# Differential attention on Trainium2: the meta keys' output product in one rounded product of stacked high and low parts

## The chip, the cores and the metric

The program runs on one core of a Trainium2 chip. The metric is the device time of one execution, in microseconds, as the median of several runs. Five engines work side by side, each through its own queue in order, and wait for one another by semaphores: TensorE (PE, with its weight loads PEld), VectorE (DVE), ScalarE (ACT), GpSimd (POOL) and SyncE (SP), which issues the transfers from HBM.

## What is computed

Two blocks of two layers each, in fp32, over 256 tokens of width 1024. The second block sets 16 meta tokens ahead of the 256, so it works on 272 tokens. The change lies in the first layer of the second block, its differential attention with 8 heads (head size 64 for the two maps, 128 for the values):

```python
q = _rms_norm(q.reshape(bsz, t, A_HEADS, 2, A_HD), qk_norm[0])
k = _rms_norm(k.reshape(bsz, t, A_HEADS, 2, A_HD), qk_norm[1])
v = v.reshape(bsz, t, A_HEADS, A_VD)
def block(qb, qpos):
    logits = jnp.einsum("bqhmd,bkhmd->bmhqk", qb, k) * scale + bias
    p = jax.nn.softmax(jnp.where(visible, logits, NEG_INF), axis=-1)
    pd = p[:, 0] - lam_full * p[:, 1]
    return jnp.einsum("bhqk,bkhe->bqhe", pd, v)
o = _rms_norm(o, subln) * (1.0 - lambda_init)
```

The last product of a head sums over three groups of keys: the 16 meta keys, and two tiles of 128 keys.

## The kernel before

Activations stand with the feature on the partitions. Every weight product is taken in three fp32r products, high by high, high by low and low by high, where the high part of a value is its rounding to fp32r and the low part the rest (lines 1991 to 1993). ACT makes the high parts of weights (w_hi), DVE and POOL the low parts (w_lo).

The mixer of the differential attention (diff_mixer on ACT, DVE and PE, and diff_steps on PE) runs a software pipeline by hand: in pass i PE makes the three parts (q, k, v) of head i, the logits of head h = i - 1 and the outputs of head b = i - 2. PE's order in a pass is: part 0, sums of squares of head i - 1 (L2292, L2293), part 1, the turns of the probabilities of head i - 2 (turn_probs, L2031), the first half of part 2, the logits (L2308), the turns of the values (turn_values, L2031), the outputs (L2328 to L2330), the second half of part 2, the sums for the output's norm (L2334). After pass 7 PE fills the gaps of the last two heads with early pieces of the next projection.

What stands on the other engines in a pass, in order:

- DVE: scaling of q and k (L1628), y_lo of head b - 1 (L1634), part 0 out of PSUM (L1513), w_lo of the next chunk's first tile (L1436), al = logits + bias (L1657), its maxima anm (L1659), part 1, asq_lo (L1672), the reciprocals ars (L1675), the difference of the two maps apd (L1678, L1681), part 2, the normed output oy (L1692). In pass 7 two parts and a larger piece of w_lo (L1397) stand ahead of al.
- ACT: the norm's factors in bank (L1051, L1052), y_hi (L1030), w_hi of the first tile (L1026), the copies of the turned probabilities apt (L1061, two tiles of keys) and apt0 (L1062, the 16 meta keys), w_hi of the other two tiles (L1026), osq (L1072), the turned values avn (L1077, L1078), squares asq (L1045), asq_hi (L1082), the exponentials al (L1087), the output norm's oln (L1091, L1092). In pass 7 no w_hi stands ahead of apt.
- POOL: w_lo of the other two tiles (L593, two operations), as soon as ACT's second w_hi is there. Ahead of the first pass it clears apt0 and the first third of avn (L749, L750).

The weights of the next heads are loaded a pass ahead. The trace gives apt0 the name apt.

The output product of the 16 meta keys uses all 128 rows: the 112 rows that hold no key are zero. It is an fp32 product, as the other two are. The last lines of a head's turns and its outputs read:

```python
turn(bank[0:META, 4, 0:META], apd[0:META, COL_M], META)
mm(bank[:, 5, 0:TOK], lhsT=avn[:, 0, :], rhs=apt0[:, :], start=True, stop=False)
```

## Time and profile before

| what | value |
|---|---|
| runs (3) | 1660.28, 1660.80, 1660.84 us, median 1660.8 |
| profiled execution | 1661.17 us, its span 1659.4 us |
| mixer of the differential attention | about 810 to 930 us of the span |

The span is the time from the first to the last instruction of the profiled execution; 1.8 us of that execution lie around it. A row of the timeline gives start, duration, engine, line, operation, output<-inputs and shapes, and in brackets the engine's idle time before it with what ended it. Equal instructions that follow each other are merged, with their count and the time from the first one's start to the last one's end. The duration of an instruction includes its tail, which overlaps the next one's start, so that the cost of an instruction in a row is the distance between starts. In the chain of waits a piece's length is what it adds to the chain.

### The profile page before, as it was taken

The page shows a single profiled execution, that of the slowest core. Times are in us where ns is not written, and L with a number is a line of the kernel's source. Part 1 is how long each engine was busy: PE and PEld are TensorE (multiplying, and loading weights), DVE is VectorE, ACT ScalarE, POOL GpSimd, SP SyncE. Part 2 cuts the span into 40 slices and gives each one's busy share as a digit, 9 for nine tenths or more (in the row PEclk, how much of TensorE's full clock was granted, in tenths as well). Part 3 has the DMA queues.
Part 4 walks back from the last instruction along what each step waited for, and adds up shares of the span by engine and source line. Part 5 has one row for each costly group of instructions (what it writes and reads, how often), then busy time and mean ns, then how long its engine had stood idle before and what let it go on. Part 6 is the DMA issues. An engine that isn't in the chain of part 4 may idle for free.

```text
span 1659.4 us, 32149 instructions
## 1 busy us (share of the span) xinstructions
PE 1646.9 (99%) x11850; PEld 1547.7 (93%) x11850; DVE 1034.4 (62%) x1376; ACT 904.3 (54%) x1391; POOL 625.1 (38%) x494
## 2 busy tenths in 40 slices
PE   9999999999999999999999999999999999999999
PEld 8998888999888899999999999999999998898887
DVE  6786656656766656545567755455554559786654
ACT  7356654455665554443477654444445347766642
POOL 6124444354343543333332233333333526334320
PEclk9999999999999999999999999999999999999999
DMA  8568877553877756666544565666656732466673
GB/s 238 158 169 248 240 198 195 153 140 103 232 223 212 190 161 182 173 180 175 152 120 111 140 190 175 179 179 178 181 173 175 188 94 67 132 190 188 179 198 106
DMA packets 540288, 284.83 MB, mean 172 GB/s; under 512 B 12665, under 2 KB 534512, under 8 KB 540208
## 3 DMA queue, kind: packets, MB, share of 16 engines
q1 hardware_dynamic: 539296, 282.37, 61.4%
q0 software_dynamic: 848, 1.33, 0.4%
q8 instruction: 55, 0.90, 0.2%
q14 instruction: 25, 0.20, 0.0%
q10 hardware_dynamic: 64, 0.02, 0.0%
HBM read 281.29 MB, written 5.53 MB: 173 GB/s over the span
## 4 chain that ended last, share of the span: by engine, by line
PE 91%; ACT 3%; DVE 2%; POOL 2%; DMA 1%; issue 1%; SPq 0%; POOLq 0%; ACTq 0%; DVEq 0%
PE bank L1991 17%; PE bank L1993 17%; PE bank L1992 17%; PE bank L2695 14%; PE bank L2697 7%; PE bank L2721 7%; PE bank L2732 3%; PE bank L2031 2%; PE bank L2004 1%; PE bank L2007 1%; PE bank L2003 1%; POOL act_both L700 1%; PE bank L2308 0%; ACT w_hi L1269 0%; PE bank L2736 0%
## 5 line engine op out<-in xcount | busy, mean ns | idle before, releaser
L1991 PE MATMUL bank<-xg_both,w_hi 128*128 128x272 f32 (+1 forms) x1490 | 433.6, 291 | 0.0
L1993 PE MATMUL bank<-xg_both,w_lo 128*128 128x272 f32 (+1 forms) x1490 | 429.3, 288 | 0.0
L1992 PE MATMUL bank<-xg_both,w_hi 128*128 128x272 f32 (+1 forms) x1490 | 427.3, 287 | 0.0
L2695 PE MATMUL bank<-xg_both,w_hi 128*128 128x512 f32 x1056 | 365.4, 393 | 0.0
L698 POOL TENSOR_TENSOR pair<-pair 128x256 f32<-128x256 f32 (+1 forms) x132 | 169.2, 1282 | 384.9 <-ACT pair L1274 384.9
L2697 PE MATMUL bank<-xg_both,w_lo 128*128 128x256 f32 x1014 | 284.4, 280 | 0.0
L1991 PEld LDWEIGHTS bank<-xg_both,w_hi 128*128 128x128 f32 x1490 | 280.5, 188 | 2.1 <-POOL w_lo L593 0.4
L1992 PEld LDWEIGHTS bank<-xg_both,w_hi 128*128 128x128 f32 x1490 | 280.8, 188 | 0.4
L1993 PEld LDWEIGHTS bank<-xg_both,w_lo 128*128 128x128 f32 x1490 | 280.5, 188 | 0.0
L840 ACT ACTIVATE w_hi<-raw 128x2816 fp32r<-128x2816 f32 (+3 forms) x71 | 165.1, 2325 | 193.3 <-PE bank L1993 102.4
L1403 DVE TENSOR_TENSOR w_lo<-raw,w_hi 128x1024 fp32r<-128x1024 f32 x132 | 162.2, 1228 | 163.8 <-ACT w_hi L850 163.8
L1397 DVE TENSOR_TENSOR w_lo<-raw,w_hi 128x2816 fp32r<-128x2816 f32 (+3 forms) x68 | 196.7, 2892 | 98.9 <-ACT w_hi L840 93.6
L2695 PEld LDWEIGHTS bank<-xg_both,w_hi 128*128 128x128 f32 x1056 | 197.8, 188 | 44.7
L635 POOL TENSOR_TENSOR ssq<-ssq,sq 128x272 f32<-128x272 f32 (+1 forms) x56 | 121.4, 2168 | 218.4 <-ACT sq L869 208.7
L2697 PEld LDWEIGHTS bank<-xg_both,w_lo 128*128 128x128 f32 x1014 | 190.5, 188 | 0.1
L2721 PE MATMUL bank<-act_both,w_hi 128*128 128x512 f32 x528 | 178.8, 395 | 3.7 <-POOL act_both L700 3.7
L857 ACT ACTIVATE w_hi<-raw 128x1024 fp32r<-128x1024 f32 x132 | 139.2, 1055 | 75.1 <-PE bank L1993 71.1
L700 POOL TENSOR_TENSOR act_both<-pair,act_both 128x256 f32 (+1 forms) x132 | 130.6, 990 | 104.2 <-ACT act_both L1278 104.2
L1409 DVE TENSOR_TENSOR w_lo<-raw,w_hi 128x1024 fp32r<-128x1024 f32 x131 | 159.8, 1220 | 11.2 <-ACT w_hi L857 11.1
L850 ACT ACTIVATE w_hi<-raw 128x1024 fp32r<-128x1024 f32 x132 | 139.3, 1055 | 31.8 <-PE bank L2697 18.9
L593 POOL TENSOR_TENSOR w_lo<-raw,w_hi 128x1024 fp32r<-128x1024 f32 (+3 forms) x28 | 84.6, 3032 | 136.3 <-ACT w_hi L840 58.2
L1991 PE MATMUL bank<-act_both,w_hi 128*128 128x272 f32 x462 | 133.1, 288 | 0.0
(413 smaller groups left out, 3172.6 us busy)
## 6 DMA issues: line engine op xcount, KB each, us to landing
raw<-in_ffn_wi SPq DMA_DIRECT2D x176, 512.0 KB, 3.9
raw<-in_ffn_wo SPq DMA_DIRECT2D x32, 1408.0 KB, 7.0
raw<-in_w_gate SPq DMA_DIRECT2D x44, 512.0 KB, 4.7
raw<-in_w_up SPq DMA_DIRECT2D x44, 512.0 KB, 4.1
raw<-in_w_down SPq DMA_DIRECT2D x16, 1408.0 KB, 7.0
raw<-in_a_w_in SPq DMA_DIRECT2D x24, 512.0 KB, 5.3
raw<-in_a_in SPq DMA_DIRECT2D x20, 512.0 KB, 6.1
raw<-in_w_o SPq DMA_DIRECT2D x16, 512.0 KB, 5.0
```

The source lines that it names most:

```text
L698: gp.tensor_tensor(up, gate, up, ALU.mult).then_inc(act_full, 1)
L700: gp.tensor_tensor(tile(f.lo, c, f.act_cols), up, tile(f.hi, c, f.act_cols).bitcast(F32), ALU.subtract).then_inc(act_ready, 1)
L840: act.activation(w_hi[slot][:, 0:stage.size], raw[slot][:, 0:stage.size], ACT.Copy).then_inc(head_ready, 1)
L1397: v.tensor_tensor(w_lo[slot][:, 0:n], raw[slot][:, 0:n], w_hi[slot][:, 0:n].bitcast(F32), ALU.subtract).then_inc(rest_ready, 1)
L1403: v.tensor_tensor(w_lo[slot][:, GATE], raw[slot][:, GATE], w_hi[slot][:, GATE].bitcast(F32), ALU.subtract).then_inc(gate_rest, 1)
L1409: v.tensor_tensor(w_lo[slot][:, UP], raw[slot][:, UP], w_hi[slot][:, UP].bitcast(F32), ALU.subtract).then_inc(rest_ready, 1)
L1991: mm(to, lhsT=w_hi[slot][:, w], rhs=hi[:, k, cols], start=start and i == 0, stop=False)
L1992: mm(to, lhsT=w_hi[slot][:, w], rhs=lo[:, k, cols], start=False, stop=False)
L1993: ins = mm(to, lhsT=w_lo[slot][:, w], rhs=hi[:, k, cols], start=False, stop=stop and i == len(order) - 1)
L2695: mm(to.rearrange("p (a b) -> p a b", a=2), lhsT=w_hi[slot][:, w], rhs=xg_both[:, :, k, f.cols], start=k == 0, stop=False)
L2697: ins = mm(to[:, 0:n], lhsT=w_lo[slot][:, w], rhs=xg_hi[:, k, f.cols], start=False, stop=k == KT - 1)
L2721: mm(to.rearrange("p (a b) -> p a b", a=2), lhsT=w, rhs=f.both[:, :, k, f.act_cols], start=start, stop=False)
```

## The change

The output product over the 16 meta keys becomes one fp32r product. Its operands apt0 and avn0 are now fp32r tiles of their own, zero but for three groups of 16 rows, at rows 0, 32 and 64 (STACK): for the probabilities high, low, high, and for the values high, high, low. ACT writes the high parts into the first group; DVE writes the other two from the first and from PSUM (low_probs and low_values). ACT's copy of apt0 goes ahead of that of apt. The semaphore a_pt now counts three steps a head (ACT twice, DVE), a_v two. The 16x16 turn takes all 128 rows. POOL clears a piece of apt and casts it to the two new tiles.

```diff
--- before.py
+++ after.py
@@ -53,6 +53,7 @@
 COL_A, COL_B, COL_M = slice(0, KEYS_A), slice(KEYS_A, KEYS_A + TOK), slice(KEYS_A + TOK, KEYS_A + TOK + META)
 LOG = KEYS_A + TOK + META
 LOGB = KEYS_A + TOK
+STACK = [slice(32 * r, 32 * r + META) for r in range(3)]
 KEY_TILES = (slice(0, META), QA, QB)
 
 
@@ -172,10 +173,10 @@
             gate2, up2 = pair2[:, 0, :, :], pair2[:, 1, :, :]
         with ExitStack() as ph:
             aqkv = sb("aqkv", [P, 2, 3, TOK], F32, ph)
-            asq, avn = sb("asq", [P, 2, TOK], F32, ph), sb("avn", [P, 3, P], F32, ph)
+            asq, avn = sb("asq", [P, 2, TOK], F32, ph), sb("avn", [P, 2, P], F32, ph)
             al, apd = sb("al", [P, 2, LOG], F32, ph), sb("apd", [P, LOG], F32, ph)
             anm, asm, ars = (sb(n, [P, 3, 2], F32, ph) for n in ("anm", "asm", "ars"))
-            apt, apt0 = sb("apt", [P, 384], F32, ph), sb("apt0", [P, TOK], F32, ph)
+            apt, apt0, avn0 = sb("apt", [P, 384], F32, ph), sb("apt0", [P, TOK], F32R, ph), sb("avn0", [P, P], F32R, ph)
             osq, oln, oy = (sb(n, [P, TOK], F32, ph) for n in ("osq", "oln", "oy"))
             asq_hi, asq_lo = (sb(n, [P, 2, TOK], F32R, ph) for n in ("asq_hi", "asq_lo"))
             halves_r = sb("halves_r", [P, P], F32R, ph)
@@ -746,8 +747,9 @@
             feed_forward(ffns[2])
             gp.wait_ge(weights_used, st["diff"].first)
             gp.tensor_copy(halves_r[:, :], halves[:, :])
-            gp.memset(apt0[:, :], 0.0)
-            gp.memset(avn[:, 0, :], 0.0).then_inc(padded, 1)
+            settle(gp.memset(apt[:, 0:TOK], 0.0))
+            gp.tensor_copy(apt0[:, :], apt[:, 0:TOK])
+            gp.tensor_copy(avn0[:, :], apt[:, 0:P]).then_inc(padded, 1)
             for c in range(2, 8):
                 g, n = st["diff"].first + c, KT * P
                 gp.wait_ge(rest_ready, g)
@@ -1058,8 +1060,8 @@
                         tiles_head(i + 1, slice(0, KT * P), diff_head)
                     if b >= 0:
                         act.wait_ge(a_turned, b + 1)
-                        act.activation(apt[:, :], bank[:, 3, 0:384], ACT.Copy)
-                        act.activation(apt0[0:META, :], bank[0:META, 4, 0:TOK], ACT.Copy).then_inc(a_pt, 1)
+                        act.activation(apt0[STACK[0], :], bank[0:META, 4, 0:TOK], ACT.Copy).then_inc(a_pt, 1)
+                        act.activation(apt[:, :], bank[:, 3, 0:384], ACT.Copy).then_inc(a_pt, 1)
                     if i == 8:
                         head_of_output(b - 1)
                         output_tile_head(1, head_ready)
@@ -1074,8 +1076,8 @@
                         act.wait_ge(a_vt, h + 1)
                         if not h:
                             act.wait_ge(padded, 1)
-                        act.activation(avn[0:META, 0, :], bank[0:META, 4, 0:P], ACT.Copy)
-                        act.activation(avn[:, 1:3, :], bank[:, 4, P:3 * P].rearrange("p (a b) -> p a b", b=P), ACT.Copy).then_inc(a_v, 1)
+                        act.activation(avn0[STACK[0], :], bank[0:META, 4, 0:P], ACT.Copy)
+                        act.activation(avn[:, :, :], bank[:, 4, P:3 * P].rearrange("p (a b) -> p a b", b=P), ACT.Copy).then_inc(a_v, 1)
                     if i < 7:
                         squares(i)
                         act.wait_ge(a_sq, i + 1)
@@ -1633,6 +1635,18 @@
                     v.wait_ge(y_hi_ready, 2 * KT + b + 1)
                     v.tensor_tensor(y_lo[:, b, :], oy[:, :], y_hi[:, b, :].bitcast(F32), ALU.subtract).then_inc(y_ready, 1)
 
+                def low_probs(b):
+
+                    v.wait_ge(a_pt, 3 * b + 1)
+                    v.tensor_tensor(apt0[STACK[1], :], bank[0:META, 4, 0:TOK], apt0[STACK[0], :].bitcast(F32), ALU.subtract)
+                    v.tensor_copy(apt0[STACK[2], :], apt0[STACK[0], :]).then_inc(a_pt, 1)
+
+                def low_values(h):
+
+                    v.wait_ge(a_v, 2 * h + 1)
+                    v.tensor_copy(avn0[STACK[1], :], avn0[STACK[0], :])
+                    v.tensor_tensor(avn0[STACK[2], :], bank[0:META, 4, 0:P], avn0[STACK[0], :].bitcast(F32), ALU.subtract).then_inc(a_v, 1)
+
                 for i in range(10):
                     h, b = i - 1, i - 2
 
@@ -1642,6 +1656,8 @@
 
                     if 0 <= h < 7:
                         scale_queries_and_keys(h)
+                    if b >= 0:
+                        low_probs(b)
                     if b > 0 and i != 8:
                         rest_of_output(b - 1)
                     take_part(0)
@@ -1671,6 +1687,7 @@
                         v.wait_ge(a_sq_hi, i + 1)
                         v.tensor_tensor(asq_lo[:, :, :], asq[:, :, :], asq_hi[:, :, :].bitcast(F32), ALU.subtract).then_inc(a_sq_lo, 1)
                     if 0 <= h < 8:
+                        low_values(h)
                         v.wait_ge(a_exp, h + 1)
                         settle(v.reciprocal(ars[:, :, :], asm[:, :, :]))
                         settle(v.tensor_scalar(ars[:, :, 1], ars[:, :, 1], lam[:, 0:1], None, ALU.mult))
@@ -2296,7 +2313,7 @@
                 def turn_values():
                     pe.wait_ge(drained, st["diff"].first + h + 1)
                     if h:
-                        pe.wait_ge(a_pt, h)
+                        pe.wait_ge(a_pt, 3 * h)
                     for t, keys in enumerate(KEY_TILES):
                         ins = turn(bank[0:width(keys), 4, t * P:(t + 1) * P], aqkv[:, q, 2, keys])
                     ins.then_inc(a_vt, 1)
@@ -2311,23 +2328,23 @@
 
                 def turn_probs():
                     pe.wait_ge(a_pd, h + 1)
-                    pe.wait_ge(a_v, h + 1)
+                    pe.wait_ge(a_v, 2 * (h + 1))
                     if h:
                         pe.wait_ge(a_orms, h)
                     for i, c in enumerate((META, KEYS_A + META, KEYS_A + META + P)):
                         turn(bank[:, 3, i * P:(i + 1) * P], apd[:, c:c + P])
-                    turn(bank[0:META, 4, 0:META], apd[0:META, COL_M], META)
+                    turn(bank[0:META, 4, 0:P], apd[:, COL_M])
                     for i, c in enumerate((0, KEYS_A)):
                         ins = turn(bank[0:META, 4, META + i * P:META + (i + 1) * P], apd[:, c:c + META])
                     ins.then_inc(a_turned, 1)
 
                 def outputs():
-                    pe.wait_ge(a_pt, h + 1)
+                    pe.wait_ge(a_pt, 3 * (h + 1))
                     if h:
                         pe.wait_ge(a_oy, h)
-                    mm(bank[:, 5, 0:TOK], lhsT=avn[:, 0, :], rhs=apt0[:, :], start=True, stop=False)
-                    mm(bank[:, 5, META:TOK], lhsT=avn[:, 1, :], rhs=apt[:, 0:SEQ], start=False, stop=False)
-                    mm(bank[:, 5, META + P:TOK], lhsT=avn[:, 2, :], rhs=apt[:, SEQ:384], start=False, stop=True).then_inc(a_o, 1)
+                    mm(bank[:, 5, 0:TOK], lhsT=avn0[:, :], rhs=apt0[:, :], start=True, stop=False)
+                    mm(bank[:, 5, META:TOK], lhsT=avn[:, 0, :], rhs=apt[:, 0:SEQ], start=False, stop=False)
+                    mm(bank[:, 5, META + P:TOK], lhsT=avn[:, 1, :], rhs=apt[:, SEQ:384], start=False, stop=True).then_inc(a_o, 1)
 
                 def out_sums():
                     pe.wait_ge(a_osq, h + 1)
```

VectorE, in the passes with heads h = 1 to 5, from the scaling of q and k to al; before:

```order
L1628 SCALAR_TENSOR_TENSOR aqkv<-aqkv,small,bank 128x272 [waits a_rms]
L1628 SCALAR_TENSOR_TENSOR aqkv<-aqkv,small,bank 128x272
L1634 TENSOR_TENSOR y_lo<-oy,y_hi 128x272 [waits y_hi_ready]
L1513 TENSOR_TENSOR aqkv<-bank,rstd 128x272 [waits parts]
L1436 TENSOR_TENSOR w_lo<-raw,w_hi 128x1024 [waits diff_head]
L1657 TENSOR_TENSOR al<-bank,bias 128x864 [waits a_logits]
```

and now (apt is here apt0):

```order
L1630 SCALAR_TENSOR_TENSOR aqkv<-aqkv,small,bank 128x272 [waits a_rms]
L1630 SCALAR_TENSOR_TENSOR aqkv<-aqkv,small,bank 128x272
L1641 TENSOR_TENSOR apt<-bank,apt 16x272 [waits a_pt]
L1642 COPY apt<-apt 16x272
L1636 TENSOR_TENSOR y_lo<-oy,y_hi 128x272 [waits y_hi_ready]
L1515 TENSOR_TENSOR aqkv<-bank,rstd 128x272 [waits parts]
L1438 TENSOR_TENSOR w_lo<-raw,w_hi 128x1024 [waits diff_head]
L1673 TENSOR_TENSOR al<-bank,bias 128x864 [waits a_logits]
```

The two new instructions wait for ACT's copy, and all that follows on VectorE stands behind them.

ScalarE, around the copies of the turned probabilities in the same passes; before:

```order
L1030 ACTIVATE y_hi<-oy 128x272 [waits a_oy]
L1026 ACTIVATE w_hi<-raw 128x1024 [waits weights_used,landed0]
L1061 ACTIVATE apt<-bank 128x384 [waits a_turned]
L1062 ACTIVATE apt<-bank 16x272
L1026 ACTIVATE w_hi<-raw 128x2048 [waits weights_used,landed0]
```

and now:

```order
L1032 ACTIVATE y_hi<-oy 128x272 [waits a_oy]
L1028 ACTIVATE w_hi<-raw 128x1024 [waits weights_used,landed0]
L1063 ACTIVATE apt<-bank 16x272 [waits a_turned]
L1064 ACTIVATE apt<-bank 128x384
L1028 ACTIVATE w_hi<-raw 128x2048 [waits weights_used,landed0]
```

The 16-row copy has changed places with the large one; what is ahead of the two and what is behind them stayed.

TensorE, the six turns of the probabilities; before:

```order
L2031 MATMUL bank<-ident,apd 128x128 x2
L2031 MATMUL bank<-ident,apd 16x16
L2031 MATMUL bank<-ident,apd 16x128 x2
L1991 MATMUL bank<-xg_both,w_hi 128x272 [waits drained]
```

and now:

```order
L2048 MATMUL bank<-ident,apd 128x128 x2
L2048 MATMUL bank<-ident,apd 16x128 x3
L2008 MATMUL bank<-xg_both,w_hi 128x272 [waits drained]
```

The 16x16 turn is a third turn of 128 rows to 16 columns; nothing else moved.

## Rows read from the trace of the kernel before

**Rows 1.** The page, busy time of each engine over the span.
```profile
PE 1646.9 (99%) x11850; PEld 1547.7 (93%) x11850; DVE 1034.4 (62%) x1376; ACT 904.3 (54%) x1391; POOL 625.1 (38%) x494
```
**Rows 2.** Timeline of PE over one pass (i = 3) and the next start.
```profile
847.36 0.92 PE L2031 MATMUL bank<-ident,apd 128*128 128x128 f32 x6
...
848.50 0.28 PE L1991 MATMUL bank<-xg_both,w_hi 128*128 128x272 f32 x1
848.87 0.29 PE L1991 MATMUL bank<-xg_both,w_hi 128*128 128x272 f32 x1
...
850.75 0.50 PE L2031 MATMUL bank<-ident,aqkv 128*16 128x128 f32 x3
851.08 0.62 PE L2328 MATMUL bank<-apt,avn 128*128 128x272 f32 x2
851.54 0.59 PE L2329 MATMUL bank<-apt,avn 128*128 128x256 f32 x2
...
860.71 0.92 PE L2031 MATMUL bank<-ident,apd 128*128 128x128 f32 x6
```
**Rows 3.** The six turns: the chain of waits, and PE's weight loads in the timeline.
```profile
847.52 0.75 PE bank L2031 x6
...
847.78 0.21 PEld L2031 LDWEIGHTS bank<-ident,apd 16*16 16x16 f32 x3 [0.17 <-issue]
```
**Rows 4.** Timeline of DVE in the same pass.
```profile
847.58 0.43 DVE L1634 TENSOR_TENSOR y_lo<-oy,y_hi 128x272 fp32r<-128x272 f32 x1
847.93 0.43 DVE L1513 TENSOR_TENSOR aqkv<-bank,rstd 128x272 f32<-128x272 f32 x1
848.29 1.22 DVE L1436 TENSOR_TENSOR w_lo<-raw,w_hi 128x1024 fp32r<-128x1024 f32 x1
850.87 1.06 DVE L1657 TENSOR_TENSOR al<-bank,bias 128x864 f32<-128x864 f32 x1 [1.35 <-PE bank L2308]
...
854.97 1.36 DVE L1672 TENSOR_TENSOR asq_lo<-asq,asq_hi 128x544 fp32r<-128x544 f32 x1 [1.49 <-ACT asq_hi L1082]
857.29 0.19 DVE L1675 RECIPROCAL ars<-asm 128x6 f32<-128x6 f32 x1 [0.95 <-ACT al L1087]
```
**Rows 5.** Timeline of ACT in the same pass.
```profile
846.88 0.43 ACT L1030 ACTIVATE y_hi<-oy 128x272 fp32r<-128x272 f32 x1 [0.93 <-DVE oy L1692]
847.22 1.04 ACT L1026 ACTIVATE w_hi<-raw 128x1024 fp32r<-128x1024 f32 x1
848.31 0.49 ACT L1061 ACTIVATE apt<-bank 128x384 f32<-128x384 f32 x1
848.70 0.37 ACT L1062 ACTIVATE apt<-bank 16x272 f32<-16x272 f32 x1
```
**Rows 6.** Groups of DVE by shape, 805 to 930 us: busy us, mean ns, idle before.
```profile
L1678 DVE TENSOR_SCALAR apd<-al,ars 128x272 f32<-128x272 f32 x8 | 2.8, 356 | 0.0
```
**Rows 7.** Timeline of POOL in the same pass.
```profile
851.01 4.74 POOL L593 TENSOR_TENSOR w_lo<-raw,w_hi 128x1024 fp32r<-128x1024 f32 x2 [8.62 <-ACT w_hi L1026]
```
**Rows 8.** Timeline of DVE, ACT and PE in pass 7 and behind it.
```profile
901.22 0.90 DVE L1628 SCALAR_TENSOR_TENSOR aqkv<-aqkv,small,bank 128x272 f32<-128x272 f32 x2 [0.94 <-ACT bank L1052]
905.29 1.05 DVE L1657 TENSOR_TENSOR al<-bank,bias 128x864 f32<-128x864 f32 x1
907.57 0.41 ACT L1087 ACTIVATE al<-al,anm 128x144 f32<-128x144 f32 x1 [0.94 <-DVE anm L1659]
911.34 0.93 DVE L1681 SCALAR_TENSOR_TENSOR apd<-al,ars,apd 128x144 f32<-128x144 f32 x3
912.32 0.97 PE L2031 MATMUL bank<-ident,apd 128*128 128x128 f32 x6
914.38 1.06 DVE L1657 TENSOR_TENSOR al<-bank,bias 128x864 f32<-128x864 f32 x1 [0.53 <-PE bank L2308]
921.43 0.98 PE L2031 MATMUL bank<-ident,apd 128*128 128x128 f32 x6 [0.58 <-DVE apd L1681]
923.25 0.72 PE L2328 MATMUL bank<-apt,avn 128*128 128x272 f32 x2
```

## The prediction

> **What bounds the kernel now.** I read the page first, then the waits and the timeline of the differential-attention stage (805 to 930 us), engine by engine. TensorE (PE) is busy for 99% of the span [rows 1], and in the stage it runs without a pause: one pass over a head lasts 860.71 - 847.36 = 13.35 us [rows 2]. So PE's own work sets the pace there, and time taken off PE counts only as long as the other two engines keep up. How far they are from PE's pace is the question of this case.
>
> DVE and ACT form a second chain beside PE, once round per pass: DVE's oy releases ACT's y_hi (L1030), behind it stand ACT's w_hi (L1026) and apt copies [rows 5]; the y_lo, a part, w_lo and al follow on DVE [rows 4], then ACT's squares and exponentials, then apd and oy on DVE. In this ring DVE now waits for PE at one point: 1.35 us before al (L1657) [rows 4]. As rows that stand back to back overlap by 0.08 us (y_lo takes 0.43, its follower starts 0.35 after it), the room is about 1.42 us. ACT has none at the copy in question: apt starts at 848.31, right behind w_hi, which ends at 848.26 [rows 5]. The other idle times of the ring are waits inside it, not room.
>
> **The change on PE.** The first output product, L2328, is fp32 and issues two instructions: it holds PE from 851.08 to 851.54, 0.46 us. An fp32r product of the same 272 columns holds it for a third of 848.87 - 848.50, 0.125 us [rows 2]. Saved: 0.34 us per head. The stacked rows add no time there, since the product used all 128 rows before as well. The 16x16 turn stands among six: in the chain they take 0.75 us, and PE's weight load pauses before it [rows 3]. Three turns that all use 128 rows take 851.08 - 850.75 = 0.33 us [rows 2], so six would take 0.66. Saved: 0.09 us per head. The Trainium skill (TensorE: Matmul & The Clock Gate, "Measured speedup vs the span model") says that a weight load overlaps matmuls in flight only when the row group differs; by it the wider turn would lose an overlap and save nothing. The pause in the row says the reverse, and I go by the row; by the rule the forecast would be 0.1 us later, the one such saving that still counts below.
>
> All eight heads together: 8 x 0.43 = 3.4 us, if PE stayed the limit.
>
> **The change on DVE and ACT.** POOL swaps two memsets for a memset and two casts some 15 us before the first use: nothing. low_values puts two small operations before the reciprocal (L1675), which waits 0.95 us for ACT [rows 4]; two operations on 16x128 cost at most 0.6: covered by the exponentials. Its new semaphore count holds up turn_probs on PE only if it came later than apd, and it stands ahead of it on the same queue.
>
> low_probs is not covered. It waits for ACT's copy apt0, which waits for y_hi and w_hi on ACT, and behind it on DVE wait y_lo, the part, w_lo and al. Start of the copy 848.31, its length 0.37, 0.04 to hand over, 0.35 for the subtraction (as y_lo to its follower), 0.27 for the copy: DVE reaches y_lo at 849.34 in place of 847.58, 1.76 us later [rows 4, 5]. PE's turn_values and outputs now wait for the pair as well; it is through at 849.42, and they start at 850.75 and 851.08 [rows 2], so that wait costs nothing. The 0.27 is my choice: a one-input operation on 272 columns is busy for 356 ns [rows 6], less the same overlap of 0.08; the other bound is a two-input one, 0.35. The rows differ little between 16 and 128 partitions (ACT's 16x272 copy still takes 0.37), so I make no discount for 16.
>
> Of 1.76 the room takes 1.42. The rest, 0.34 us, is pushed into al, the exponentials, apd, oy, y_hi, and so into the start of the next copy: it adds up. The pass is then 13.35 + 0.34 = 13.7 us, and it is DVE and ACT's, with PE waiting. PE's saving does not help, since nothing in this ring waits for PE any more. That happens in four passes (head 2 to 5): +1.36. The first pass, where there is no y_hi ahead of the copy, I take as even.
>
> **The end of the stage.** In the pass with al of head 6 there is no idle time before al (905.29), and ACT's exponentials wait for it by 0.94 [rows 8]. DVE's scaling ahead of the pair waits 0.94 us for ACT and so comes late with the rest, and ACT has no w_hi ahead of its copy there; so only the two operations themselves count: +0.62, to 1.98. The apd of that head ends at 911.34 + 0.93 = 912.27, and PE's turns start at 912.32 [rows 8]: no room at all. So PE, which by its savings would come earlier, stands still for about 2 us or more. For head 7, al has 0.53 + 0.08 us of room [rows 8] against 0.62: +0.0, to 2.0. Its turns were already waited for by 0.58 us (921.43), and the outputs then came 923.25 - 921.43 = 1.82 later [rows 8]. Now this stretch is 1.82 - 0.09 (turn) - 0.39 (apt behind apt0, not before it) + 0.04 + 0.35 + 0.36 (both new operations, to the end) = 2.09: +0.27. The shorter product takes back 0.34. Sum: 1.98 + 0.02 + 0.27 - 0.34 = **+1.9 us**. After the stage PE is busy throughout, so the difference reaches the end.
>
> The profiled execution took 1661.17 us, so 1663.1; the median of the runs is 0.37 less, 1660.8, and my forecast is **1662.7 us**. That is 0.11%; I call anything within 0.2% (3.3 us), about what a measurement of this kernel tells from no change, the same. Bounds of the two operations: with the copy at 0.35, six more times 0.08, +0.5; with both at 0.25, nearest to the 16-column rows, -0.7. So 1662.0 to 1663.2.
>
> **Rivals.**
> (a) The cover holds in the four passes: if the pieces of the ring overlap more than I add up, PE keeps the pace, 4 x 0.43 = 1.7 us early, but the last two heads still wait as worked out: by the time of head 7's outputs +0.62 + 0.27 - 0.34 and the 0.3 that the ring is late at head 5. About -0.9: 1659.9. For it: the shortfall is only 0.34 of 1.76. Against it: apt stands right behind w_hi. Chance 0.13.
> (b) All of PE's saving arrives, 3.4 us: 1657.4. It needs room at 912.32 as well, where there is 0.05. Chance 0.04.
> (c) On the other side, slower: the new pair costs more than single rows show. At 1.0 us in place of 0.62, 0.38 x 6 = 2.3 more: 1665.0. It decides from 0.85 us per pair on (1.4 us more). Chance 0.10.
> (d) Also slower: POOL's w_lo, two operations of 4.74 us in all, starts at 851.01 [rows 7], and asq_lo beside it takes 1.36 and ends 0.58 after POOL [rows 4], so it is held up by POOL. If the new delay put DVE's w_lo (L1436) behind POOL's start, DVE would stand for up to 2.37 us more in each pass: four passes, +5 to +9 us, 1668. But POOL waits for ACT's second w_hi, which also comes behind the copies: from copy start to POOL 2.7 us, to DVE's w_lo 1.75. The order holds unless the pair takes 0.95 more. Chance 0.03. The Trainium skill (SBUF — State Buffer, "SBUF: two separate sides") calls this an exclusive lock between GpSimd and DVE operations with two SBUF inputs; asq_lo in the trace agrees.
> (e) fp32r saves nothing on PE: then only the last 0.34 is missing, 1663.0. Part of my forecast, 0.03.
>
> **How the numbers follow.** Forecast 0.67, with (e) 0.70. Faster by over 0.2% is (b) and a bit of (a): 0.05. Slower by over 0.2%, above 1664.1, is (c), (d) and a tail of the forecast: 0.14. Same: 0.81. The range leaves out (b), (d) and the far side of (c): 1659.5 to 1665.0.
>
> **What would show it.** The passes in the stage last 13.6 to 13.8 us, not 12.9. PE waits in each of them from head 3 or 4 on, by 0.6 to 0.9 us, for apd at the turns or for asq_lo at the sums, and by about 2 us at head 6's turns. No idle time is left on DVE before al in these passes; the new pair starts 0.4 us after ACT's apt0 does. The first product issues one instruction of 0.29 us per head, and the six turns take 0.66. I am wrong if DVE still waits for PE before al: then (a) or (b) holds; if the pair takes over 0.85 us, (c).

## The result, and the profile after

The changed kernel took 1664.58 us (median of 11 runs, 1664.24 to 1666.18) beside 1660.84 us (11 runs) for the kernel before: a ratio of 1.0024, 95% interval 1.0016 to 1.0032. That is 3.7 us more. The forecast was 1662.7 us, with 1662.0 to 1663.2 as the bounds of its own sum and 1665.0 as the end of the whole range: its sign was right, its size (1.9 us) half of what came, and the time lies inside the range only because a rival had stretched it. It lies just past the 0.2% that I had called "the same", though the interval reaches to both sides of that. The profiled execution took 1664.9 us with a span of 1663.2 us, against 1661.17 and 1659.4 before.

The page, which answers to [rows 1]:

```profile
PE 1645.9 (99%) x11842; PEld 1547.2 (93%) x11842; DVE 1045.6 (63%) x1408; ACT 903.6 (54%) x1391; POOL 626.2 (38%) x495
```

PE issues eight matmuls fewer, the eight second halves of the first product, and is still listed as busy for 99%: on this question the page alone says nothing. The timeline of PE over one pass (i = 4), which answers to [rows 2] and [rows 3]:

```profile
859.56 0.82 PE L2048 MATMUL bank<-ident,apd 128*128 128x128 f32 x6
...
862.85 0.50 PE L2048 MATMUL bank<-ident,aqkv 128*16 128x128 f32 x3
863.10 0.37 PE L2345 MATMUL bank<-apt,avn 128*128 128x272 f32 x1
863.31 0.60 PE L2346 MATMUL bank<-apt,avn 128*128 128x256 f32 x2
...
869.61 0.37 PE L2309 MATMUL bank<-asq_hi,halves_r 128*128 128x272 f32 x1 [0.51 <-DVE asq_lo L1688]
...
873.21 0.82 PE L2048 MATMUL bank<-ident,apd 128*128 128x128 f32 x6
```

The turns take 0.82 us (0.92 before), and the first product holds PE until 863.31, for 0.21 us in place of 0.46 (another 0.08 us are saved just ahead of it: the turns of the values take 863.10 - 862.85 = 0.25 to the product, and took 0.33 [rows 2]). But the pass is 873.21 - 859.56 = 13.65 us long, 0.30 more than before, and PE has a new wait, for asq_lo. The timeline of DVE in the next pass, which answers to [rows 4]:

```profile
888.91 0.43 DVE L1641 TENSOR_TENSOR apt<-bank,apt 16x272 fp32r<-16x272 f32 x1 [0.91 <-ACT apt L1063]
889.36 0.29 DVE L1642 CAST apt<-apt 16x272 fp32r<-16x272 f32 x1
889.68 0.44 DVE L1636 TENSOR_TENSOR y_lo<-oy,y_hi 128x272 fp32r<-128x272 f32 x1
890.04 0.43 DVE L1515 TENSOR_TENSOR aqkv<-bank,rstd 128x272 f32<-128x272 f32 x1
890.39 1.22 DVE L1438 TENSOR_TENSOR w_lo<-raw,w_hi 128x1024 fp32r<-128x1024 f32 x1
891.52 1.05 DVE L1673 TENSOR_TENSOR al<-bank,bias 128x864 f32<-128x864 f32 x1
```

The 1.35 us of idle time before al is gone, and DVE waits 0.91 us for ACT's copy instead. The pair takes 889.68 - 888.91 = 0.77 us from start to start. ACT, which answers to [rows 5]:

```profile
887.56 1.04 ACT L1028 ACTIVATE w_hi<-raw 128x1024 fp32r<-128x1024 f32 x1
888.51 0.37 ACT L1063 ACTIVATE apt<-bank 16x272 fp32r<-16x272 f32 x1
```

The chain of waits names the same ring: over this stretch it runs through DVE and ACT alone, from the copy through the pair to al and on to the exponentials, and no PE row is in it.

```profile
847.50 0.38 ACT apt L1063
847.90 0.43 DVE apt L1641
848.34 0.29 DVE apt L1642
848.67 0.44 DVE y_lo L1636
849.11 0.35 DVE aqkv L1515
849.46 1.13 DVE w_lo L1438
850.59 0.98 DVE al L1673
```

So far it is as forecast. The end of the stage is not. Timelines of DVE, POOL and PE, pass 8 and behind it [rows 8]:

```profile
915.36 0.43 DVE L1641 TENSOR_TENSOR apt<-bank,apt 16x272 fp32r<-16x272 f32 x1
915.80 1.60 DVE L1642 CAST apt<-apt 16x272 fp32r<-16x272 f32 x1
917.44 1.06 DVE L1673 TENSOR_TENSOR al<-bank,bias 128x864 f32<-128x864 f32 x1
...
914.64 2.35 POOL L761 TENSOR_TENSOR w_lo<-raw,w_hi 128x1024 fp32r<-128x1024 f32 x1 [18.41 <-ACT w_hi L1039]
...
913.80 0.87 PE L2048 MATMUL bank<-ident,apd 128*128 128x128 f32 x6 [1.66 <-DVE apd L1698]
...
917.55 0.49 PE L2048 MATMUL bank<-ident,aqkv 128*16 128x128 f32 x3 [1.83 <-DVE apt L1642]
```

The copy of head 6 takes 1.60 us in place of 0.29. It starts while POOL's w_lo runs and ends at 917.40, 0.41 us after POOL (914.64 + 2.35 = 916.99). PE stands still for it by 1.83 us, and directly behind, the clock that PE is granted halves (windows of one us; the columns are length, busy time of PE, PEld, DVE, ACT and POOL, clock, DMA share, GB/s):

```profile
917.00:918.00 1.00, 0.45 (x4) 0.48 (x5) 0.97 (x2) 0.00 (x0) 0.25 (x1) 0.97 0.00 0
918.00:919.00 1.00, 1.00 (x5) 0.82 (x4) 0.97 (x3) 0.00 (x0) 0.00 (x0) 0.50 0.00 0
919.00:920.00 1.00, 1.00 (x6) 1.00 (x5) 1.00 (x4) 0.43 (x2) 0.00 (x0) 0.50 0.00 0
920.00:921.00 1.00, 1.00 (x6) 1.00 (x6) 1.00 (x2) 1.00 (x6) 0.00 (x0) 0.50 0.00 0
921.00:922.00 1.00, 1.00 (x9) 1.00 (x8) 0.69 (x3) 1.00 (x5) 0.00 (x0) 0.83 0.00 0
```

0.50 is the lower of the two levels, 1.2 GHz. It lasts from 918 to some way past 921.

**A ruler for the stage.** All runs below are measured the same way: from the start of POOL's cast of halves, ahead of the stage, to al of a head and to the start of the last y_lo.

| us from the cast's start | al of head 5 | al of head 6 | al of head 7 | last y_lo |
|---|---|---|---|---|
| before (cast at 808.35) | 82.58 | 96.94 | 106.03 | 119.52 |
| after (cast at 807.65) | 83.87 | 99.11 | 109.79 | 123.92 |
| later by | 1.29 | 2.17 | 3.76 | 4.40 |

In the trace these are 890.93, 905.29, 914.38 and 927.87 before, and 891.52, 906.76, 917.44 and 931.57 after. In steps: the passes up to head 5 give 1.29, head 6 0.88, head 7 1.59 (forecast: 0.02), the rest 0.64. In the last of these PE runs at half clock for a while.

### The profile page after: what moved, and what is told of

It reads as the page before. It is cut to its first block, busy times and chain, and to the rows that moved or that the text cites. A ratio compares the mean times of both kernels' runs of the same rounds, so it can differ in the third digit from the quotient of the medians.

```text
span 1663.2 us, 32166 instructions
## 1 busy us (share of the span) xinstructions
PE 1645.9 (99%) x11842; PEld 1547.2 (93%) x11842; DVE 1045.6 (63%) x1408; ACT 903.6 (54%) x1391; POOL 626.2 (38%) x495
## 4 chain that ended last, share of the span: by engine, by line
PE 87%; DVE 6%; ACT 4%; POOL 1%; issue 1%; DMA 0%; SPq 0%; POOLq 0%; DVEq 0%; ACTq 0%
PE bank L2008 16%; PE bank L2010 16%; PE bank L2009 16%; PE bank L2712 14%; PE bank L2714 7%; PE bank L2738 7%; PE bank L2749 3%; PE bank L2048 1%; PE bank L2024 1%; PE bank L2020 1%; PE bank L2021 1%; ACT al L1089 1%; POOL act_both L701 1%; DVE w_lo L1399 1%; ACT w_hi L1271 0%
```

## The experiments

Each ran beside the kernel before on the same chip, but not all on one chip, so ratios to the kernel before are compared, not times; their 95% intervals stand in brackets. "Stage" is the ruler's length, from one profiled execution each. A "hold" is an instruction that takes longer than elsewhere and ends just after one of another engine.

**turn_only**: the kernel before with the wider turn alone.

```
-                    turn(bank[0:META, 4, 0:META], apd[0:META, COL_M], META)
+                    turn(bank[0:META, 4, 0:P], apd[:, COL_M])
```

> The kernel before with the 16x16 turn taken over all 128 rows, and nothing else of the change. If the 0.09 us pause before the narrow turn goes, the six turns of a head take 0.66 us in the chain in place of 0.75, in eight places; the last heads wait for apd anyway, so about 0.5 us less than before (1660.3). Rival, the row-group rule: an overlap is lost and nothing gained, 0 to 0.1 us more, six turns at 0.75 or above.

Measured: 1660.1 us, ratio 0.9995 (0.9986 to 1.0004); stage 118.80, 0.72 less. Passes of 13.26 us instead of 13.36: PE's saving of 0.10 per pass is real where PE is the limit. The interval of the time includes 1, so it is the passes that show it: al comes every 13.25 to 13.27 us.

```profile
862.97 1.06 DVE L1657 TENSOR_TENSOR al<-bank,bias 128x864 f32<-128x864 f32 x1 [1.24 <-PE bank L2308]
```

**no_pairs**: the changed kernel without both pairs on DVE; the rows of the low parts and of the second high parts stay zero.

```
-                    v.wait_ge(a_pt, 3 * b + 1)
...
-                    v.tensor_copy(apt0[STACK[2], :], apt0[STACK[0], :]).then_inc(a_pt, 1)
+                    return
...
-                    pe.wait_ge(a_pt, 3 * (h + 1))
+                    pe.wait_ge(a_pt, 2 * (h + 1))
```

> The change without VectorE's two pairs of instructions, so the meta keys' product is that of the high parts alone: the two correction terms, probabilities' low by values' high and high by low, are left out. Theory (VectorE's pair closes the ring of VectorE and ScalarE): passes of 12.9 us, VectorE waits for TensorE before al again by about 0.9 us, no lowered clock, time 2.4 us below before (1658.4). Rival, the slowdown comes from elsewhere (order of ScalarE's two copies, the fp32r product, GpSimd's casts): the passes stay at 13.7 us and the time at 1664.

Measured: 1658.76 us, 0.9985 (0.9976 to 0.9994); stage 117.12, 2.40 less than before. Passes of 12.92: PE's whole saving is 13.36 - 12.92 = 0.44 us per pass (forecast 0.43), DVE waits for PE again, and the clock stays at 1.00. The order of ScalarE's copies, the fp32r product and GpSimd's casts are all still there, so none of them slows the kernel. What does lies in the pairs: 123.92 - 117.12 = 6.8 us, 0.7 of it by the clock (see changed_again). Of the two pairs it is that of the probabilities: in the changed kernel VectorE still waits 0.58 us for the exponentials behind the pair of the values (870.59).

```profile
876.37 1.06 DVE L1669 TENSOR_TENSOR al<-bank,bias 128x864 f32<-128x864 f32 x1 [0.91 <-PE bank L2321]
```

**pair_twice**: a second subtraction and copy into a tile that nobody reads.

```
+                    v.tensor_tensor(spare[STACK[1], :], bank[0:META, 4, 0:TOK], apt0[STACK[0], :].bitcast(F32), ALU.subtract)
+                    v.tensor_copy(spare[STACK[2], :], apt0[STACK[0], :])
                     v.tensor_copy(apt0[STACK[2], :], apt0[STACK[0], :]).then_inc(a_pt, 1)
```

> The pair on the probabilities is done twice (the first time into a spare tile that nobody reads): one more subtraction and one more copy, 0.77 us, in each of eight passes on VectorE. Theory (the pair stands in a ring of waits that is closed through VectorE in the passes 3 to 7, so that each pass is longer by it): passes of 14.4 us instead of 13.66, and with the ends 6 us or so above the changed kernel: 1670.7 us (1669.5 to 1672). Rival (the excess is made in the stage's end alone, and the passes are held by something else): passes stay at 13.7 and the time under 1667.

Measured: 1670.28 us, 1.0052 (1.0038 to 1.0066); stage 128.37. Passes of 14.25, not 14.4. The two added operations cost 0.56 us from start to start and not 0.77, and every bit of it, 14.25 - 13.67 = 0.58, shows in the pass: the ring is closed with no room. DVE's timeline shows why they cost less:

```profile
849.39 0.43 DVE L1642 TENSOR_TENSOR apt<-bank,apt 16x272 fp32r<-16x272 f32 x1 [0.91 <-ACT apt L1064]
849.75 0.42 DVE L1643 TENSOR_TENSOR spare<-bank,apt 16x272 fp32r<-16x272 f32 x1
850.18 0.29 DVE L1644 CAST spare<-apt 16x272 fp32r<-16x272 f32 x1
850.40 0.28 DVE L1645 CAST apt<-apt 16x272 fp32r<-16x272 f32 x1
850.72 0.44 DVE L1637 TENSOR_TENSOR y_lo<-oy,y_hi 128x272 fp32r<-128x272 f32 x1
```

Where an operation writes at the same first partition as the one ahead of it (32 and 32, 64 and 64), it starts 0.07 us before that one has ended; where the partition changes (32 to 64, 64 to 0), it starts 0.01 to 0.04 us after the end. The real pair changes it at each step, so it never gets the overlap of 0.08 that the prediction took off twice. Behind the scaling of q and k it is the same: y_lo started 0.82 us after it before the change (901.22 to 902.04), the pair now starts 0.93 after it (901.80 to 902.73), with ScalarE's copy done at 902.37. That it is the change of partition is read from these rows; no run varies it alone.

**from_psum**: the second high group is rounded from PSUM instead of copied in SBUF.

```
-                    v.tensor_copy(apt0[STACK[2], :], apt0[STACK[0], :]).then_inc(a_pt, 1)
+                    v.tensor_copy(apt0[STACK[2], :], bank[0:META, 4, 0:TOK]).then_inc(a_pt, 1)
```

> As the change, but VectorE makes the second group of high parts of the probabilities from PSUM, not from the SBUF copy. Theory (the 1.60 us of that instruction at head 6 is a wait for GpSimd's w_lo): it takes 0.4 us there as everywhere, the clock of TensorE does not fall after it, so 1.3 + 0.65 = 2.0 us less than the change (1662.6); the passes of the ring stay at 13.7. Rival, the instruction is long there for another reason (ScalarE beside it, the semaphore): it stays long and the time stays at 1664.6.

```profile
916.42 0.43 DVE L1642 CAST apt<-bank 16x272 fp32r<-16x272 f32 x1
...
915.27 2.37 POOL L761 TENSOR_TENSOR w_lo<-raw,w_hi 128x1024 fp32r<-128x1024 f32 x1 [18.56 <-ACT w_hi L1039]
```

Measured: 1664.27 us, 1.0019 (1.001 to 1.0028); stage 123.01. The copy isn't held any more with POOL's w_lo beside it (0.43 us), and head 7's al comes 9.50 us after head 6's in place of 10.68. But a read of PSUM costs 0.14 us more in every pass (13.80), which I had left out of the expectation, and that had returned 0.8 us by head 6. Of the 2.0 us expected the stage shows 0.91, and beside changed_again (below), in which the clock doesn't fall either, only 0.18.

**pool_later**: the changed kernel, but POOL's split of the last stage's tile waits until head 6's meta probabilities are whole.

```
+            gp.wait_ge(a_pt, 21)
             gp.wait_ge(tile_head, 5)
```

> GpSimd's split of the last weight tile's part (the 2.35 us subtraction w_lo, L761) also waits until head 6's meta probabilities are whole, so that it no longer runs beside VectorE's copy of the pair. Theory (the copy was held until GpSimd's instruction had ended, and the wait of TensorE that this made brought the clock down): in the last-but-one pass the copy takes 0.3 us instead of 1.60, the granted clock stays at 1.0 in the stage's last stretch, and the time is the changed kernel's 1664.6 less 1.3 and 0.65, about 1662.6 us (1662.2 to 1663.2); the passes before stay at 13.66 us. Rival (the copy is long there because ScalarE or the transfers load SBUF at that place): the copy stays near 1.6 us and the time at 1664.6. A second rival: GpSimd's later part is waited for by TensorE at the output projection, and the gain comes back as a wait there.

```profile
916.18 0.29 DVE L1643 CAST apt<-apt 16x272 fp32r<-16x272 f32 x1
...
916.55 2.36 POOL L762 TENSOR_TENSOR w_lo<-raw,w_hi 128x1024 fp32r<-128x1024 f32 x1 [19.99 <-DVE apt L1643]
```

Measured: 1664.27 us beside 1661.45, 1.0018 (1.0009 to 1.0027); stage 122.95. The copy is back to 0.29 us, so it was POOL that held it. But only 0.97 us of the expected 1.95 came: the clock fell all the same (0.50 from 916 to 918), now behind the standstill of 1.67 us before head 6's turns, and al of head 7 then waited 0.43 us for PE. The step of the expectation that failed is "the held copy brings the clock down". The second rival is out: up to 1000 us TensorE has no wait for GpSimd's later part.

**pair_later**: in the passes 2 to 7 the pair stands behind DVE's first split of the pass.

```
-                    if b >= 0:
+                    if b >= 0 and i > 7:
                         low_probs(b)
...
+                        if 0 <= b < 6:
+                            low_probs(b)
```

> As the change, but VectorE's pair for the probabilities stands behind w_lo of the first tile (in pass 7 behind the two parts), so that it takes the place of the wait before al. Theory: the pair fits into the 1.3 us of room, passes of 12.9 us as without it, the end of the stage keeps the wait at head 6 and the 1.3 us for GpSimd; 1660.84 + 0.5 and up to 0.65 for the clock, so 1661.4 to 1662.0. Rival, the pair itself and not its place costs: passes stay near 13.7 and the time at 1664, or TensorE now waits at the turns of the values by more than 0.5 us a pass.

Measured: 1662.49 us, 1.0007 (0.9998 to 1.0016); stage 121.27. Passes of 12.91 to 13.08, PE's pace again; the held copy (1.62) and the clock's fall stay.

**act_copy** and **later_act**: ScalarE makes the second high group, VectorE only subtracts; later_act has pair_later's place besides.

```
-                        act.activation(apt[:, :], bank[:, 3, 0:384], ACT.Copy).then_inc(a_pt, 1)
+                        act.activation(apt[:, :], bank[:, 3, 0:384], ACT.Copy)
+                        act.wait_ge(a_pt, 3 * b + 1)
+                        act.activation(apt0[STACK[2], :], apt0[STACK[0], :], ACT.Copy).then_inc(a_pt, 1)
```

> ScalarE makes the second high group (a copy from SBUF behind its two copies), and VectorE does the subtraction alone. Theory: the ring is 0.33 us shorter on VectorE (passes of 13.35 us, as before the change), no VectorE copy is left that GpSimd's instruction could hold, and the clock stays at 1.0 at the end: 1661.1 us (1660.6 to 1661.8), no different from the kernel before. Rival (ScalarE's added copy is itself on the path from the turns to outputs, since TensorE waits for all three parts): passes of 13.6 us or more and 1663 us.

> Both edits that the runs so far point to: ScalarE makes the second high group, and in the passes 2 to 7 VectorE's subtraction stands behind its first split of the pass (behind the logits' bias wait's predecessor) and not at the pass's head. Theory (with VectorE's ring relieved TensorE bounds the passes again, now with the shorter first product and turn, and nothing is held at the end): passes of 12.95 to 13.0 us and 1659.5 us (1658.9 to 1660.3), under both kernels. Rival (the later subtraction makes TensorE wait before outputs for apt0 by as much as it frees VectorE, or the copy on ScalarE does): 1661 us or more.

Measured: act_copy 1662.28 us, 1.0006 (0.9997 to 1.0015), stage 120.38, passes 13.42; later_act 1661.62 us, 1.0001 (0.9992 to 1.001), stage 120.12, passes 13.4 and not 13.0. Against the expectations, by the ratios, 0.7 and 1.5 us too much. In later_act the passes make it up, 13.4 in place of 13.0 four times. In act_copy's stage, 0.86 us longer than before, they give 0.31; the other 0.56 is head 6's step (14.92 against 14.36), which is the subtraction with its lost overlap, 0.44 + 0.11. The passes are held in both by asq_lo, which lies in the chain of waits. Timelines of DVE and POOL in later_act:

```profile
881.61 2.18 DVE L1691 TENSOR_TENSOR asq_lo<-asq,asq_hi 128x544 fp32r<-128x544 f32 x1 [1.49 <-ACT asq_hi L1086]
...
878.44 4.77 POOL L594 TENSOR_TENSOR w_lo<-raw,w_hi 128x1024 fp32r<-128x1024 f32 x2 [8.68 <-ACT w_hi L1028]
```

asq_lo takes 0.72 to 0.73 us where POOL is idle beside it, in the first two passes. Here it takes 2.18 and ends at 883.79, 0.58 us after POOL (883.21). In no_pairs it is 867.54 + 1.67 against POOL's 863.88 + 4.75, again 0.58. POOL starts when ACT's 1.9 us split w_hi is done, and ACT's added copy stands in front of that split: 0.43 us on ACT become 0.5 us of asq_lo, and of the pass. It is rival (d)'s mechanism, with ACT and not DVE as the one that moves. That it is this copy, later_split tests next.

**later_split** puts the results together: pair_later's place, DVE's copy for heads 0 to 4, ACT's copy from head 5 on, where ACT has no such split left.

```
+                    if b < 5:
+                        ins = v.tensor_copy(apt0[STACK[2], :], apt0[STACK[0], :])
...
+                        if b >= 5:
+                            act.wait_ge(a_pt, 3 * b + 1)
+                            ins = act.activation(apt0[STACK[2], :], apt0[STACK[0], :], ACT.Copy)
```

> The pair stands behind VectorE's split in the passes 2 to 7, as in pair_later; heads 0 to 4 keep VectorE's copy, and for heads 5 to 7, where ScalarE has no first-tile split left, ScalarE makes the second high group. Theory (in the passes the limit of act_copy and later_act was GpSimd's split, which starts behind ScalarE's 1.91 us split and so later by ScalarE's added copy, and whose end VectorE's asq_lo waits out; in the stage's end the limit was the held copy): passes of 12.95 to 13.05 us, head 6's step 14.8, head 7's 9.1, no fall of the clock, and a stage about 1 us shorter than before the change: 1660.1 us beside a kernel before of 1661.1, ratio 0.9994 (0.9988 to 1.0000). Rival (GpSimd's split is not what held the passes of later_act): passes of 13.4 us and a time at or above the kernel before.

> later_split once more, beside the changed kernel on the same chip, since its interval reached from 0.9983 to 1.0001. Theory: the stage is 1.0 us shorter than before the change, 0.9992 to 0.9995 of the kernel before, and 4 to 5 us under the changed kernel. Rival (the 0.9992 was the chip's or the call's): 1.0000 or more.

Measured: 1659.92 us, 0.9992 (0.9983 to 1.0001), stage 118.48; on another chip 1659.67 us, 0.9993 (0.9984 to 1.0002), stage 118.49. Steps of al 12.91 to 13.08, 14.94 for head 6, 9.05 for head 7, as expected: without ScalarE's copy the passes are short again, and without VectorE's copy head 7's step falls from pair_later's 10.69 to 9.05. DVE's timeline shows that it waits for PE again, and PE's waits from 805 to 932 us (total, times, longest) that no standstill is over 1.1 us:

```profile
876.37 1.06 DVE L1681 TENSOR_TENSOR al<-bank,bias 128x864 f32<-128x864 f32 x1 [0.26 <-PE bank L2333]
```

```profile
PE bank L2056 <- DVE apd L1706: 1.6, 2, 1.1
PE bank L2353 <- ACT apt L1067: 0.5, 1, 0.5
PE bank L2056 <- ACT apt L1067: 0.3, 1, 0.3
```

The whole change, placed this way, is 4.9 us faster than as it was made (1664.53 against 1659.67, one chip). Against the kernel before it is 1.4 us better in both medians and 1.0 us shorter in the stage (1.6 us gained up to head 5, 0.6 given back at head 6), but both intervals just include 1: the times show no difference.

**narrow_turn** is the changed kernel with the turn of 16 rows put back; **changed_again** is the changed kernel once more.

> The changed kernel with the 16x16 turn as it was before the change (16 rows, 16 columns), all the rest of the change kept. Theory (in the changed kernel the turns end before ScalarE has finished its split, so in the passes their 0.10 us are hidden; they show in the stage's end alone, twice at most): passes of 13.67 us as in the changed kernel and 1664.8 us (1664.2 to 1665.4). Rival (the turn lies in the ring): passes of 13.77 us and 1665.5 us.

> The changed kernel itself, for the comparison with later_split on one chip: 1.0020 to 1.0028 of the kernel before; passes of 13.67 us, the copy of head 6 held to 1.6 us and the clock down behind it as in the first profile. Rival (the held copy and the clock's fall were an accident of one execution): a copy of 0.3 us or a clock of 1.0 there.

Measured: narrow_turn 1666.27 us beside 1661.36, 1.003 (1.0018 to 1.0042), stage 124.32 with passes of 13.67: in the ring the turn is hidden, as expected. The step of head 7 is that of the changed kernel too (10.70, 10.68). The stage is 0.40 us longer: 0.11 in the step to the second al (12.34, 12.23), the rest behind al of head 7. By the ratios the time is about 1 us above the changed kernel's and higher than expected, but the intervals overlap, and all six runs have a mean clock of 0.998 or 0.999, so what the wider turn is worth inside the change stays open. changed_again: 1664.53 us beside 1661.04, 1.0023 (1.0014 to 1.0033). The ring (13.67) and the held copy (1.61 us) are there again, but the clock isn't down:

```profile
916.15 1.61 DVE L1642 CAST apt<-apt 16x272 fp32r<-16x272 f32 x1
...
917.91 0.49 PE L2048 MATMUL bank<-ident,aqkv 128*16 128x128 f32 x3 [1.83 <-DVE apt L1642]
...
919.00:920.00 1.00, 1.00 (x10) 1.00 (x9) 1.00 (x4) 0.79 (x3) 0.00 (x0) 1.00 0.00 0
920.00:921.00 1.00, 1.00 (x10) 1.00 (x9) 1.00 (x3) 0.93 (x6) 0.00 (x0) 1.00 0.00 0
```

Its stage is 931.25 - 808.06 = 123.19, 3.67 more than before. The first profile had 4.40, so the clock's fall is worth 0.7 us there and isn't part of every execution. Of the 21 runs of the changed kernel the nine with a mean clock of 1.000 took 1664.1 to 1664.6 us, the five with 0.998 took 1665.1 to 1666.2. The median of the first eleven is one with 1.000.

## Why the prediction was half right

By its own steps, with the profile of changed_again for the size where the clock matters:

- **PE's saving**: 0.43 forecast, 0.44 measured where PE is the limit (no_pairs). The part of the turn is 0.10 (turn_only), as the row said. The Trainium skill (TensorE: Matmul & The Clock Gate, "The mechanism") says that a weight load overlaps matmuls in flight only when the row group differs. The prediction misapplied this: the narrow turn's rows 0 to 15 lie in a row group that the turns of 128 rows use as well, so by the rule the wider turn had no overlap to lose, and no run here decides on the rule.
- **The ring**: room 1.42, need 1.76, excess 0.34 per pass. Measured 0.32 in each of four passes, 1.29 up to head 5 (forecast 1.36), and pair_twice shows it closed. That the need came out at 1.76 was luck: two terms in it were off and cancelled. The pair takes 0.77 and not 0.62 (from start to start the subtraction takes 0.44, the copy 0.33), since the overlap that was taken off isn't there; and ScalarE's copy starts 0.95 behind w_hi and not 1.09, with the small copy now in first place.
- **Head 6**: +0.62 forecast, +0.88 measured. The pair's true length explains 0.15 of the difference; the other 0.11 is the overlap that y_lo had with the scaling and the pair has not (0.82, 0.93).
- **Head 7**: +0.02 forecast, +1.59 measured. This is the step that failed. It set 0.53 + 0.08 us of room against a pair of 0.62; the pair's length and its lost overlap make that 0.28 late. The other 1.31 us are the hold: POOL's w_lo of the next stage (L761) runs at that place, and the copy was held until it had ended. The working had the mechanism, as rival (d), and looked for it at DVE's w_lo in the four passes only; it never asked of the added copy itself what POOL does beside it at each of its eight places. In seven of eight it has no w_lo there; at the eighth the kernel before already showed one, beside the place where the copy would come:

```profile
913.16 2.37 POOL L759 TENSOR_TENSOR w_lo<-raw,w_hi 128x1024 fp32r<-128x1024 f32 x1 [17.35 <-ACT w_hi L1037]
```

pool_later, from_psum and later_split all remove the hold. None of them shows its 1.31 us as time gained by itself: in pool_later the clock, in from_psum the read of PSUM takes part of it back.

- **Outputs of head 7**: +0.27 forecast, +0.30 measured (924.85 to 926.97 in changed_again, 2.12 against 1.82). **The shorter product**: -0.34, seen (926.97 to 931.25 against 923.25 to 927.87).
- **The clock**: not in the working. It adds 0.7 us to the profiled execution and little to the median.

Sum: 1.29 + 0.88 + 1.59 + 0.30 - 0.34 = 3.7, against 3.67 in changed_again's stage and 3.74 between the medians. Without the hold it would be 2.4, my estimate from this sum.

The rivals: (a) and (b) fall with the missing idle time before al; (e) falls with no_pairs. (c) had the result's size, 1665, by another road: the pair costs 0.77 in seven places, less than the 0.85 from which (c) decides, and 2.1 in the eighth. It is (c) that had stretched the range beyond 1663.2, so that 1664.6 lies in it is luck. (d) kept its order, by 0.80 us and not 0.95: in the changed kernel VectorE's w_lo starts at 863.05, POOL's at 863.85. Here POOL is the one that is held: its first w_lo takes 2.67 us and not 2.38, which costs the pass nothing, as it isn't in the chain.

The Trainium skill (SBUF — State Buffer, "SBUF: two separate sides") says that VectorE and GpSimd share a pair of ports by an exclusive lock, which an instruction holds to its end; VectorE takes part with operations in a two-port mode or with two SBUF inputs. The trace agrees for asq_lo (it ends 0.57 to 0.59 us after POOL wherever the two meet) and, which I had not read out of it, for a copy of one SBUF input on 16 partitions (1.60 us for 0.29). It agrees also in what isn't held: the same copy out of PSUM (0.43 us in from_psum).

## What to carry to other kernels

Ask of each added instruction, at each of its places in the program, what the other engines run in that very microsecond: one short copy under a long GpSimd subtraction cost four times the excess of a whole pass. A saving on the engine that is 99% busy counts only up to the room of the ring beside it; here the wait for the copy and the pair took 1.76 us where 1.42 were free, and moving the pair behind one instruction brought passes of 13.0 us back. An added operation that writes at other partitions than its neighbours may not overlap them, as here; price it without the overlap. Before work is handed to a third engine, look for what starts behind it there: ScalarE was half idle, and its 0.43 us still reached TensorE through GpSimd's start.

## What the runs showed of the hardware

- A VectorE copy from SBUF to SBUF of 16x272 elements takes 0.29 us. Beside GpSimd's subtraction it took 1.27 to 1.62 in five profiles (after, changed_again, narrow_turn, pair_later, pair_twice), always ending 0.41 or 0.42 us after it. From PSUM it takes 0.43 us and is not held, and nor is the pair's subtraction, with one input in PSUM and one in SBUF (0.43 us at 915.36, with GpSimd busy from 914.64 on).
- asq_lo (128x544) takes 0.73 us alone and up to 2.18 beside GpSimd, always ending 0.57 to 0.59 us after GpSimd. In the kernel before it was 1.36 [rows 4], so the hold was there already; a later start of GpSimd makes it longer.
- VectorE operations back to back, neither waiting for the other's result, overlap by 0.07 to 0.09 us in these rows, but not where the first partition of what they write changes (0, 32 and 64 here): 0.36 and 0.22 us from start to start against 0.43 and 0.32 in pair_twice.
- The clock fell to 0.50 in this stretch in five of the seven profiles in which TensorE had stood still for 1.65 us or longer: the changed kernel's first, narrow_turn, pair_later (1.22 and 1.85 us) and pool_later (1.67), for some 3.4 us each, and pair_twice (1.67 and 1.28), for some 6.8. It stayed at 1.00 in changed_again, with the same 1.66 and 1.83 as the first, and in from_psum (1.65). In the seven profiles in which no standstill was over 1.11 us it never fell here. So a long standstill was there in each profile with a fall, but did not always bring one; what decides stays open.
- An fp32r product of 272 columns in place of the fp32 one and six turns of one height in place of two heights save 0.44 us together per pass, of which the turn's height is 0.10.
